# Half of the x_lo rests of the second block's norms moved from VectorE to GpSimd

## The edit

In the norms with 512 columns, the rest of the second half (n = 1) is taken by GpSimd in two instructions: it adds the shift to `y` in place, waits for that, and subtracts `x_hi` into `x_lo`. VectorE keeps its one instruction for the first half. Each half has a signal of its own (`lo`, `lo_too`), and `multiply_pair`, the reuse of `ac` and the first SiLU of an FFN wait for both, or for the one of their half. The norm with 256 columns keeps its instructions. In the other places `ready` becomes a list with one entry.

```diff
--- before.py
+++ after.py
@@ -289,7 +289,8 @@
         pe = self.nc.tensor
         assert self.w_used.n == p, (self.w_used.n, p)
         for k in range(nk):
-            pe.wait_ge(*ready(k))
+            for w in ready(k):
+                pe.wait_ge(*w)
             xh, xl = (fr(a) for a in x(k))
             for c, out in enumerate(outs):
                 if k == 0:
@@ -396,7 +397,7 @@
     x_at = lambda k: (b.x_hi[:, k, :], b.x_lo[:, k, :])
 
     def tensor():
-        m.multiply_pair(bank[0:2], p0, KT, x_at, lambda k: x.x_ready.at(k + 1))
+        m.multiply_pair(bank[0:2], p0, KT, x_at, lambda k: [x.x_ready.at(k + 1)])
         for i in range(KT):
             if i >= 2:
                 pe.wait_ge(*s.y.at(i - 1))
@@ -521,7 +522,7 @@
     first_bank, sums, squares = m.bank[3][:, T:N], m.bank[3][:, 0:T], m.bank[7][:, 0:T]
     dev_at = lambda k: n.dev.at(k + 1) if k < 2 else s.gated.at(k + 1)
     parts = lambda ap: ap.rearrange("p k (q t) -> p k q t", q=4)
-    y_in = (lambda k: y_ready[k]) if ahead else lambda k: s.y_ready.at(k // 4 + 1)
+    y_in = (lambda k: [y_ready[k]]) if ahead else lambda k: [s.y_ready.at(k // 4 + 1)]
 
     def pooled():
         pool.wait_ge(*(before or m.finished.all()))
@@ -1999,7 +2000,7 @@
 
     def __init__(self, m, l, s, nt):
         self.m, self.l, self.s, self.nt = m, l, s, nt
-        self.sig = m.signals(pe="summed brought", act="squared root hi", dve="half rstd_in rstd y lo")
+        self.sig = m.signals(pe="summed brought", act="squared root hi", dve="half rstd_in rstd y lo", pool="lo_too")
         self.items = [(k, n) for k in range(KT) for n in range(nt // T)]
         self.bank = m.bank[7][:, 0:nt]
 
@@ -2044,7 +2045,8 @@
 
     def ready(self, k):
 
-        return self.sig.lo.at((k + 1) * (self.nt // T))
+        g = self.sig
+        return [g.lo.at(k + 1), g.lo_too.at(k + 1)] if self.nt == N else [g.lo.at(k + 1)]
 
     def scalar(self, p1):
         m, g, act = self.m, self.sig, self.m.nc.scalar
@@ -2059,12 +2061,19 @@
                            bias=mod_col(m, self.l, 3 * self.s, k, n)).then_inc(*g.hi.up())
 
     def rest(self, i):
-        m, g, dve, (k, n) = self.m, self.sig, self.m.nc.vector, self.items[i]
+        m, g, (k, n) = self.m, self.sig, self.items[i]
         half = slice(n * T, n * T + T)
-        dve.wait_ge(*g.hi.at(i + 1))
-        dve.scalar_tensor_tensor(fr(self.lo[:, k, half]), m.ac[:, k % 4, half],
-                                 mod_col(m, self.l, 3 * self.s, k, n), self.hi[:, k, half],
-                                 ADD, SUB).then_inc(*g.lo.up())
+        x, hi, lo = m.ac[:, k % 4, half], self.hi[:, k, half], fr(self.lo[:, k, half])
+        shift = mod_col(m, self.l, 3 * self.s, k, n)
+        if n == 0:
+            m.nc.vector.wait_ge(*g.hi.at(i + 1))
+            m.nc.vector.scalar_tensor_tensor(lo, x, shift, hi, ADD, SUB).then_inc(*g.lo.up())
+        else:
+            pool, G_ = m.nc.gpsimd, m.G
+            pool.wait_ge(*g.hi.at(i + 1))
+            pool.tensor_scalar(x, x, shift, None, ADD).then_inc(*G_.did())
+            pool.wait_ge(*G_.done())
+            pool.tensor_tensor(lo, x, hi, SUB).then_inc(*g.lo_too.up())
 
     def vector(self, p1):
         m, g, dve, V, H = self.m, self.sig, self.m.nc.vector, self.m.V, self.m.H
@@ -2078,7 +2087,7 @@
         for i, (k, n) in enumerate(self.items):
             half = slice(n * T, n * T + T)
             if i >= ring:
-                dve.wait_ge(*g.lo.at(i - ring + 1))
+                dve.wait_ge(*self.ready(k - 4)[n])
             if i >= 2:
                 self.rest(i - 2)
             if i == 3:
@@ -2182,7 +2191,8 @@
             if i >= 4:
                 act.wait_ge(*s.u.at(i - 3))
             else:
-                act.wait_ge(*norm.sig.lo.at(len(norm.items)))
+                for w in norm.ready(KT - 1):
+                    act.wait_ge(*w)
             act.activation(ac[:, j, 0:nt], bank[2 * j], ACT.Silu).then_inc(*s.silu.up())
             m.round_w(p + 2)
             m.round_w(p + 3)
@@ -2414,7 +2424,7 @@
         return s.added.at(k + 1) if k < KT - 1 else end
 
     def tensor():
-        m.multiply_pair(bank[0:2], p0, KT, x_at, lambda k: s.ready.at(k // 4 + 1))
+        m.multiply_pair(bank[0:2], p0, KT, x_at, lambda k: [s.ready.at(k // 4 + 1)])
         for i in range(2, KT):
             if i == 7:
                 pe.wait_ge(*s.added.at(1))
```

## What the kernel has to compute

```python
def rms_norm(x, g):
    xf = x.astype(jnp.float32)
    y = xf * lax.rsqrt(jnp.mean(xf * xf, axis=-1, keepdims=True) + EPS)
    return (y * g.astype(jnp.float32)).astype(x.dtype)

def modulate(h, shift, scale):
    return h * (1 + scale[:, None, :]) + shift[:, None, :]

def half_ffn(h, g, shift, scale, gate, w1, w3, w2):
    return h + 0.5 * gate[:, None, :] * swiglu(modulate(rms_norm(h, g), shift, scale), w1, w3, w2)

...
        x = half_ffn(x, norm_g[l, 0], mod_x[0], mod_x[1], mod_x[2], ffn_w1[l, 0], ffn_w3[l, 0], ffn_w2[l, 0])
        ctx = half_ffn(ctx, norm_g[l, 0], mod_c[0], mod_c[1], mod_c[2], ffn_w1[l, 0], ffn_w3[l, 0], ffn_w2[l, 0])
        hx = modulate(rms_norm(x, norm_g[l, 1]), mod_x[3], mod_x[4])
        hc = modulate(rms_norm(ctx, norm_g[l, 1]), mod_c[3], mod_c[4])
```

## The kernel as it stood

| | us |
|---|---|
| median of 3 timed executions | 3313.55 (3309.6 to 3318.57) |
| profiled execution, its own time | 3318.32 |
| span of the profile | 3317.0 |
| PE busy | 2998.5 (90%) |
| DVE busy | 1639.4 (49%) |
| ACT busy | 1006.3 (30%) |
| POOL busy | 84.6 (3%) |
| chain of waits that ended last | PE 81%, DVE 11%, DMA 3%, ACT 3% |

### One profiled run, no edit

One profiled execution on the slowest core, in us unless ns is written; L12 is line 12 of the kernel. 1 busy time (PEld: TensorE's weight loads), 2 busy tenths in 40 slices (PEclk: granted clock), 3 DMA queues, 4 the chain that ended last, 5 costly groups with the idle time before them and its releaser, 6 DMA issues.

```text
span 3317.0 us, 43032 instructions
## 1 busy us (share of the span) xinstructions
PE 2998.5 (90%) x18450; PEld 2469.7 (74%) x18450; DVE 1639.4 (49%) x2640; ACT 1006.3 (30%) x1604; POOL 84.6 (3%) x131
## 2 busy tenths in 40 slices
PE   7997689998889899999987899999999999886898
PEld 7983578777679778887634578887888878773898
DVE  5786272467576643324254343324333243774554
ACT  3422231222244432223324332223222223223443
POOL 0012100000000000000000000000000000000000
PEclk9998889899999999999978999999999999887899
DMA  5559634432535422223100122222222324000354
GB/s 208 173 175 320 189 117 143 150 127 102 204 131 178 145 82 97 86 91 125 61 26 1 39 89 90 85 96 98 89 102 79 112 93 141 11 29 1 116 171 133
DMA packets 63646, 373.66 MB, mean 113 GB/s; under 512 B 11336, under 2 KB 12840, under 8 KB 28576
## 3 DMA queue, kind: packets, MB, share of 16 engines
q1 hardware_dynamic: 53744, 350.77, 30.8%
q0 software_dynamic: 7376, 19.62, 2.2%
q10 hardware_dynamic: 2336, 0.52, 0.1%
HBM read 365.16 MB, written 3.29 MB: 111 GB/s over the span
## 4 chain that ended last, share of the span: by engine, by line
PE 81%; DVE 11%; DMA 3%; ACT 3%; issue 1%; POOL 0%; DVEq 0%; ACTq 0%; POOLq 0%
PE psum L282 18%; PE psum L284 18%; PE psum L283 18%; PE psum L1367 3%; PE psum L2331 2%; PE psum L2827 2%; DMA ring<-in_ada_s 2%; PE psum L2820 1%; PE psum L720 1%; PE psum L299 1%; PE psum L2354 1%; DVE w_lo L269 1%; PE psum L300 1%; PE psum L301 1%; DVE st L2386 1%
## 5 line engine op out<-in xcount | busy, mean ns | idle before, releaser
L269 DVE TENSOR_TENSOR w_lo<-ring,w_hi 128x1024 fp32r<-128x1024 f32 (+3 forms) x527 | 572.2, 1093 | 717.4 <-ACT w_hi L261 716.1
L282 PE MATMUL psum<-x_hi,w_hi 128*128 128x512 f32 (+1 forms) x2448 | 833.3, 340 | 22.8 <-DVE w_lo L269 17.0
L283 PE MATMUL psum<-x_lo,w_hi 128*128 128x512 f32 (+1 forms) x2448 | 826.3, 338 | 0.0
L284 PE MATMUL psum<-x_hi,w_lo 128*128 128x512 f32 (+1 forms) x2448 | 826.0, 337 | 0.0
L261 ACT CAST w_hi<-ring 128x1024 fp32r<-128x1024 f32 (+3 forms) x527 | 490.3, 942 | 852.8 <-PE psum L284 764.5
L282 PEld LDWEIGHTS psum<-x_hi,w_hi 128*128 128x128 f32 x2448 | 465.3, 190 | 81.7 <-DVE w_lo L269 19.9
L284 PEld LDWEIGHTS psum<-x_hi,w_lo 128*128 128x128 f32 x2448 | 465.7, 190 | 49.8
L283 PEld LDWEIGHTS psum<-x_lo,w_hi 128*128 128x128 f32 x2448 | 465.7, 190 | 49.2
L282 PE MATMUL psum<-u_hi,w_hi 128*128 128x512 f32 (+1 forms) x704 | 258.8, 368 | 3.1 <-DVE w_lo L269 3.0
L284 PE MATMUL psum<-u_hi,w_lo 128*128 128x512 f32 (+1 forms) x704 | 255.2, 363 | 0.0
L283 PE MATMUL psum<-u_lo,w_hi 128*128 128x512 f32 (+1 forms) x704 | 255.2, 363 | 0.0
(11 more groups left out here) (553 smaller groups left out, 3957.2 us busy)
## 6 DMA issues: line engine op xcount, KB each, us to landing
ring<-in_ada_r SPq DMA_DIRECT2D x40, 1024.0 KB, 5.0
ring<-in_conv_in SPq DMA_DIRECT2D x32, 1024.0 KB, 4.9
ring<-in_ada_s SPq DMA_DIRECT2D x32, 1024.0 KB, 10.6
ring<-in_f00a SPq DMA_DIRECT2D x22, 1024.0 KB, 4.9
ring<-in_f01a SPq DMA_DIRECT2D x22, 1024.0 KB, 4.9
ring<-in_f10a SPq DMA_DIRECT2D x22, 1024.0 KB, 4.9
ring<-in_f11a SPq DMA_DIRECT2D x22, 1024.0 KB, 4.9
ring<-in_ple SPq DMA_DIRECT2D x32, 640.0 KB, 3.9
```

The lines of the kernel that those rows point to most:

```text
L269: dve.tensor_tensor(fr(lo[:, 0:w]), self.ring[:, c % NS, at:at + w], hi[:, 0:w], SUB).then_inc(*self.lo_done.up())
L282: pe.matmul(out, wh, xh, start=start and k == 0, stop=False)
L283: pe.matmul(out, wh, xl, start=False, stop=False)
L284: mm = pe.matmul(out, wl, xh, start=False, stop=stop and end)
```

## Timing with the edit

Run time stayed within half a per cent, up by 0.42%.

| | before | after |
|---|---|---|
| median of 10 timed executions each, us | 3314.64 | 3326.2 |
| range, us | 3309.6 to 3320.0 | 3323.5 to 3340.0 |
| ratio, 95% interval | | 1.0042 [1.0028, 1.0056] |
| span of the profile, us | 3317.0 | 3326.0 |
| POOL busy, us | 84.6 | 154.6 |

The kernel became slower by 0.42%: 11.6 us between the medians, 13.9 us by the ratio. VectorE lost only 11.5 us of busy time and GpSimd gained 70.

The account below looks back on a forecast made before the run. It took TensorE's own matmuls to bound each norm between first rest and last tile. A first x_lo 1.45 us late plus 0.6 us of slower tiles made 2.05 us in five norms, 10 us: 3324 us, 8 in 10 between 3312 and 3341.

Parts of the forecast that it names:

- What was removed is off the path: Eight VectorE rests of 0.48 us per norm; removal gains nothing, as the last rest ends 0.7 us before TensorE needs it.
- The first x_lo comes 1.45 us late because GpSimd can't work beside VectorE's long w_lo: Second half's first x_lo in each norm: 0.4 us late from two instructions, 1.45 if the 1.22 us w_lo shuts GpSimd out.
- All of that lateness reaches the end: Norm's TensorE stretch, 12.7 us from first to last tile: the first rest's 1.45 us delay counts in full in each norm.
- A tile takes 1.9 us, 0.6 us in all behind TensorE's pace: GpSimd's tiles: 0.48 + 0.72 + 0.2 + 0.48 behind a VectorE rest; 13.3 us over seven tiles against 12.7.
- The limit of 1.8 us per tile: TensorE's pair in a norm: only a cadence slower than 12.7 us over 7 tiles, besides the first rest, can move the end.
- The mutual exclusion: SBUF access in the norms: VectorE instructions with two SBUF inputs and GpSimd ones reading SBUF exclude each other; no earlier row shows it.

Follow-up runs that it names:

- w_lo two items later: Kernel after, with the w_lo subtraction of the pair's second weight part two items later in VectorE's order in the 512-column norms; 3328.12 us, ratio to before 1.0034.
- the subtraction first: Kernel after without GpSimd's addition, so its subtraction alone makes the second half's rest and began 0.35 us ahead of w_lo; 3315.6 us, ratio to before 0.9995.

## Review

### Why the prediction was right, and where its sum was not

The forecast was 3324 us, 10 more than before; the measured time is 3326.2, 11.6 more. The main cause of the slowdown is that GpSimd needs 1.72 us per tile for the two dependent instructions of a rest (0.93 us addition, 0.08 handing over, 0.74 subtraction, whose last 0.03 lie beside the next addition), so that in each of five norms the last x_lo is ready 16.60 us after the norm's first y instruction (2305.04 - 2288.44) instead of 14.37 (2297.27 - 2282.90). TensorE used to start its last tile at 14.93 (2297.83 - 2282.90). With GpSimd's addition shortened, and nothing else changed, the loss shrank: 10.9 us in the five norms at 0.926 us, 7.0 at 0.851 (a constant in place of the shift), 3.8 at 0.613 (half the columns). Five norms lose 2.12 to 2.24 us each, 10.9 us together, of a measured difference of 11.6 us between medians (ratio 1.0042 [1.0028, 1.0056]). With the addition left out, and GpSimd still doing the subtraction, the time was that of before (0.9995 [0.9985, 1.0004]); with the rest back on VectorE and all the new signals kept, too (0.9994 [0.9984, 1.0005]).

- **What was removed is off the path.** Right: its removal gave nothing back, for without GpSimd's addition the kernel ran at the time of before, not under it. The slack was smaller than the 0.7 us that were read: the 2297.99 of the chain is where it takes up TensorE's last tile, whose first matmul started at 2297.83 by the timeline, 0.56 us behind the last rest.
- **The first x_lo comes 1.45 us late because GpSimd can't work beside VectorE's long w_lo.** The lateness was right: TensorE's first matmul stands 3.76 us behind the first y instruction, before 2.38, so 1.38 us late. Its make-up was half wrong. The addition took 0.93 us where 0.48, VectorE's time for its whole rest, was assumed, and w_lo stretched the subtraction from 0.73 to 1.13 us, 0.4 us and not 1.0. w_lo itself kept its 1.22 us.
- **All of that lateness reaches the end.** This step failed. After the change GpSimd's first x_lo does not stand in the chain of waits at all: GpSimd idled 0.45 us behind it, until the second tile's x_hi was there, and its additions and subtractions from that one (4.10 us behind the first y) to the last x_lo (16.60) set the end. With the addition halved in width the first x_lo was as late, but the norms lost 0.75 us each, not 1.4. Why TensorE can make a late start good is to be seen in the granted clock: before, the pair ran at half of full speed (1.2 GHz) from 2285.2 to 2291.0, after only from 2292.2 to 2296.4:

```profile
2285.20:2291.00 5.80, 5.71 (x13) 0.50 0.50 181
2292.00:2298.60 6.60, 6.60 (x31) 1.00 0.00 0
```

```profile
2292.20:2296.40 4.20, 4.20 (x10) 0.50 0.69 250
2297.00:2305.00 8.00, 7.62 (x32) 1.00 0.00 0
```

  These are windows of before and of after (stretch, its us, PE busy us (count), granted clock, DMA share, GB/s). In both the clock rose between 8.0 and 9.1 us behind the first y instruction, although the pair began 1.38 us later, and in the other four norms too at about the same place (7.5 to 8.4 us before, 7.1 to 8.3 after). So a later start loses time in which TensorE would have run at half speed. The prediction counted TensorE's 12.7 us from first to last tile as if it did not depend on the start; with the addition halved it was 11.5 (3.75 to 15.26 us behind the first y).
- **A tile takes 1.9 us, 0.6 us in all behind TensorE's pace.** The mean was 1.85 us ((16.60 - 3.66) / 7), but for another reason. The forecast built it from cheap instructions and a wait of 0.48 us behind a VectorE rest at every tile. In truth the bare pace is already 1.72 us, and with VectorE's rest reading PSUM in place of one SBUF input the norms won only 0.4 us each, not 7 x 0.48. The mis-sized terms are the addition, 0.93 us for 0.48, and that wait; the subtraction's 0.72, for which no row stood, was close (0.74). The limit of 1.8 us per tile, under which a pace was said not to matter, was wrong too: it is the mean of TensorE's tiles at both clocks, and at full clock a tile takes 1.36. With a constant in the addition a tile took 1.64 us ((2304.49 - 2301.21) / 2), and the norms still lost 1.4 us each. So a slow pace costs more than 0.6 us.
- **The mutual exclusion.** The Trainium skill, page "SBUF — State Buffer", section "SBUF: two separate sides", gives VectorE instructions with two SBUF inputs and GpSimd ones that read SBUF one shared pair of ports, which one holds for its whole instruction while the other waits. The runs show the conflict in both directions: GpSimd's subtraction at 1.13 to 1.45 us beside w_lo against 0.73 without it, w_lo at 1.46 us for 1.22 where the subtraction began first, and a VectorE rest at 1.02 us for 0.48. Between w_lo and the subtraction the later one lost nearly what was left of the earlier: 0.40 us where 0.54 were left (after), 0.71 of 0.87 (the halved addition), 0.50 of 0.65 (w_lo two items later), 0.24 of 0.38 (the subtraction first). With GpSimd's addition it is otherwise: w_lo began 0.33 us into one of 0.92 us and took its normal 1.22.
- **A term that was left out.** In the three norms that lead into an FFN the SiLU's table load waits for the last x_lo. Before, it ended at 2298.63, 0.08 us ahead of the SiLU, so that there the last rest had hardly any slack. After, it ran from 2305.13 to 2306.41 and the SiLU began at 2306.43, 0.48 us behind the other product's first matmul of that tile (2305.95), where before it was 0.20 (2298.71 - 2298.51): 0.28 us of the load came onto the path. The third feed-forward stage's 2.18 us are so made up: the last tile's first matmul 1.81 us later (16.74 for 14.93), 0.09 that this tile's first product took longer, 0.28 of the table load.

So 2.05 us per norm were forecast and 2.18 measured, from 1.45 for the late start and 0.6 for the pace. The late start alone is worth at most 0.75 and was not on the path; GpSimd's pace makes 1.4 or more, of which VectorE's rests make 0.4. That the sum came out near was luck: one term was too large by about what the other was too small.

### What to carry to other kernels

Before work goes from a busy engine to an idle one, compare the new engine's time per item, dependent instructions and handing over included, with the pace of the consumer and not with the busy share: here 1.72 us met TensorE's 1.36 us per tile at full clock (before, 2297.99 - 2296.63 in the chain between two tiles' first matmuls). A mean over a stretch at two clocks, 1.8 us here, hides that. One fused VectorE instruction of 0.48 us became two GpSimd instructions of 1.75 us, while the half of the work that stayed had never held the consumer up. Where a consumer starts cold, a late first item may cost less than its lateness, and a slow pace more.

### What the runs showed of the hardware that was not expected

- GpSimd's one-input addition on 128 x 256 float32, in place and with a per-partition scalar, takes 0.926 us, more than its two-input subtraction (0.742 us). With a constant it takes 0.851, over 128 columns 0.613 us; a straight line through the two widths gives 2.4 ns a column and about 0.3 us fixed. GpSimd's fill costs 0.89 ns a column. The Trainium skill, page "GPSIMD Engine Reference", section "Elementwise — side-by-side cycle accounting", gives 4497 ns for a two-input addition over 2048 columns, 2.2 ns a column. By that rate, an estimate, 256 columns would take 0.56 us; this case's subtraction takes 0.742. Whether the difference is a fixed price no run here shows.
- From the end of GpSimd's addition to the start of the subtraction that waits for it lie 0.07 us.
- A VectorE rest that started 0.02 us ahead of a GpSimd subtraction lost 0.54 us to it (1.02 for 0.48 us), while the subtraction kept its 0.73 us. Where a rest started 0.01 us ahead of a GpSimd addition it was the addition that got longer, 1.19 us for 0.92, and the rest kept its 0.48.
